# Banded attention with PSUM re-shared (three score buffers, single transpose and output banks), whole-width score matmuls, and the weight exponentials of the merge computed one pass earlier

## The chip, the cores and the metric

The kernel runs on all 8 cores of one Trainium2 chip. Each core takes one sequence of the batch (8 sequences of 8192 tokens) and does the whole layer for it; the cores exchange nothing. The metric is the device time of the slowest core in microseconds (us).

## The reference, cut to what matters

One decoder layer. Eight heads (group A) do causal attention over a window of 128 with sinks, eight heads (group B) do three dilated branches on shared q, k and v, merged by their softmax denominators. Then a projection, a residual add, a SwiGLU FFN and a final norm.

```python
DILATED_BRANCHES = ((128, 1), (512, 4), (2048, 16))
...
    s = jnp.where(mask, s, -jnp.inf)
    m = jnp.max(s, axis=-1)
    p = jnp.exp(s - m[..., None])
    denom = jnp.sum(p, axis=-1)
    o = jnp.einsum('nkgbqs,nkbsd->nkgbqd', p, vw.astype(jnp.float32)) / denom[..., None]
    lse = m + jnp.log(denom)
...
    w = jax.nn.softmax(jnp.stack(lses, axis=0), axis=0)
    out = jnp.sum(w[..., None] * jnp.stack(outs, axis=0).astype(jnp.float32), axis=0)
...
    mixed = jnp.concatenate([rmsnorm(oa, g_out_a[l]), rmsnorm(ob, g_out_b[l])], axis=-1)
    x = x + jnp.einsum('bse,ed->bsd', mixed, w_o[l])
    h = rmsnorm(x, g_ffn[l])
    act = jax.nn.silu(jnp.einsum('bsd,df->bsf', h, w_gate[l])) * jnp.einsum('bsd,df->bsf', h, w_up[l])
    x = x + jnp.einsum('bsf,fd->bsd', act, w_down[l])
return rmsnorm(x, g_final)
```

Every block of 128 queries sees its own block of keys and the one before it (256 columns of scores). A branch with dilation 4 or 16 does this on every 4th or 16th token.

## The kernel before, in words

The program has three phases with a wait of all engines between them. Phase A (the input projection, `phase_a`) is not touched. Phase B is the attention, phase C is everything behind it. Each engine runs its own instruction stream, written out in the order of the Python loops; there is no scheduler, and semaphores alone order the engines against each other.

**Phase B.** The unit of work is a quad: four heads of one block of 128 queries. There are 512 of them, 128 of group A and 384 of group B (128 for each dilation, `dl` of 1, 4, 16), taken in groups of 16. For a quad n the engines do this:

- PE, `pe_scores(n)`: the masks are added by identity matmuls of 256 columns (4 with `mhi`, and in group B 4 more with `mlo`), then two score matmuls per head with 64 rows, one for the previous block (L687) and one for the own block (L689), into `sps`. Heads 0 and 2 use partitions 0 to 63, heads 1 and 3 use 64 to 127.
- DVE, `dve_max(n)`: two reductions give the negated maximum (L770).
- ACT, `act_exp(n)`: four exponentials from `sps` into `pb` (L741).
- PE, `pe_transposes(n)`: eight transposes of `pb` into `ptp` (L700).
- ACT or DVE copies `ptp` to `pts` (L749, L779): ACT three times in four, DVE the fourth.
- PE, `pe_pv(n)`: eight matmuls into `op` (L716, L718).
- DVE, `dve_copy_o(n)`: `op` to `usb` (L783), which SP stores to `usc`.

The engines run these with fixed lags: PE's iteration n is scores(n), transposes(n-2), pv(n-3), and ACT's is exp(n), copy(n-2). DVE's is max(n), copy(n-2) where it is DVE's, copy_o(n-4). PSUM has eight banks: four `sps` (two quads), two `ptp`, two `op`. Three waits of PE guard their reuse: scores(n) on exp(n-2), transposes(n) on the copy of n-2, and pv(n) on copy_o(n-2).

**Phase C.** A pass R does 256 tokens (two tiles t). Its 22 gate/up steps f (16 matmuls each into the four-deep ring `pg`; ACT does silu into `sg`, DVE multiplies into `actT`) are followed by four groups of 22 down matmuls into `pm`. The front of pass R+1 is split into stages 0 to 11 that are strewn between the steps f of pass R by the table `OFFS`. Stage 0 is the merge weights: DVE makes differences of maxima (`dve_weights`, L1165 to L1174) and POOL raises e to them (L1124, `ww`). Stage 1 is DVE's scaling of the attention output by these weights (`dve_scale_o`, L1181 to L1202), stages 2 to 4 sum, normalise and write `mx` (L1221), stage 5 is PE's transposes of `mx` (L992), stage 7 the output projection (L1002). POOL also makes every reciprocal root of the norms (`pool_rstd`, L1113 and L1116), in order with the powers. After the down groups DVE adds the residual (L1157) and scales the output (`dve_y`, L1236).

## Time and profile before

| | |
|---|---|
| median of 3 runs | 4825.5 us (4762.1 to 4962.14) |
| the profiled execution | 4762.6 us, its span 4761.6 us |
| cores in it | 4744.2 to 4761.6 us, granted clock 0.935 to 0.940 |
| phase A | 0 to 762 us |
| phase B, group A | 762 to 1078 us, 128 quads |
| phase B, group B | 1078 to 2119 us, 384 quads |
| phase C | 2119 to 4762 us, of which 68 us fill and 2575 us are 32 passes |

The profiled execution is the one to calculate against: it is as fast as the fastest of the three runs, and the median stands 63 us above it. All times of instructions below are of core 6, the slowest, in that execution. A row of the timeline gives the start, the length, engine, line, operation, what it writes and reads, how many instructions are merged in it, and in brackets how long the engine had been idle before it and on what.

### The profile page before, as it was taken

Reading aid. Unit: us, or ns where it says so; the run is one execution under the profiler, and the core shown is the slowest. Engines: PE = TensorE matmul, PEld = TensorE weight load, DVE = VectorE, ACT = ScalarE, POOL = GpSimd, SP = SyncE. Lnnn points to the kernel's source line nnn. Section 1 sums busy time; section 2 is a strip of 40 time slices with the busy share of each in tenths; the row PEclk is TensorE's granted clock in tenths of the full one; section 3 lists DMA queues with packets and bytes.
Section 4 is the critical chain, followed back from the end, with each engine's and each line's share of the span. In section 5 each row is a group of like instructions: output and inputs, shape, how many; then the busy total and the mean of one; then the engine's idle time right before and its main releaser. Section 6 shows DMA issues by size and latency. Waiting matters only on the chain.

```text
span 4761.6 us, 97708 instructions; the slowest of 8 cores (4744.2 to 4761.6 us)
## 1 busy us (share of the span) xinstructions
PE 3964.9 (83%) x34609; PEld 2702.5 (57%) x34800; DVE 2157.7 (45%) x4395; ACT 1994.6 (42%) x4217; POOL 729.1 (15%) x664
## 2 busy tenths in 40 slices
PE   5888897777888888875989898989888988898888
PEld 2444444555666666653656666656666666566666
DVE  3343445776666666653333333333433333433332
ACT  3323335887788788762222222222222222222222
POOL 1111110000000000002222212131313131213120
PEclk9889999999999999987989899989899999999999
DMA  6767653343333333125212111111111111111110
GB/s 215 225 218 237 187 180 100 111 148 103 101 94 103 101 101 95 44 82 196 73 37 72 37 65 44 59 50 59 50 56 53 55 54 55 55 55 55 52 57 19
DMA packets 271210, 447.11 MB, mean 94 GB/s; under 512 B 30224, under 2 KB 180368, under 8 KB 267664
## 3 DMA queue, kind: packets, MB, share of 16 engines
q1 hardware_dynamic: 270736, 440.84, 28.9%
q8 instruction: 292, 4.78, 0.4%
q14 instruction: 182, 1.49, 0.1%
HBM read 280.71 MB, written 160.07 MB: 93 GB/s over the span
## 4 chain that ended last, share of the span: by engine, by line
PE 52%; issue 14%; ACT 11%; DVE 8%; POOL 7%; DMA 5%; SPq 3%; DVEq 0%; ACTq 0%; POOLq 0%
PE pg L1020 17%; PE pm L1034 13%; PE mm L279 6%; ACT pb L741 5%; POOL ww L1124 5%; PE pm L1002 4%; ACT pts L749 4%; DVE usb L770 4%; PE sps L674 2%; PE sps L677 2%; PE sps L687 2%; PE sps L689 1%; PE op L716 1%; DMA vsc<-vp 1%; DMA wcs<-w_down 1%
## 5 line engine op out<-in xcount | busy, mean ns | idle before, releaser
L741 ACT ACTIVATE pb<-sps,usb 128x256 bf16<-128x256 f32 (+1 forms) x2048 | 788.6, 475 | 250.9 <-DVE usb L770 249.2
L1020 PE MATMUL pg<-h2T,Wg 128*128 128x256 bf16 x5632 | 792.8, 288 | 116.5 <-DVE actT L1246 110.5
L770 DVE TENSOR_REDUCE usb<-sps 128x2 f32<-128x512 f32 (+1 forms) x1024 | 637.2, 665 | 467.0 <-PE sps L689 466.6
L1020 PE MATMUL pg<-h2T,Wu 128*128 128x256 bf16 x5632 | 771.2, 282 | 0.0
L1091 ACT ACTIVATE sg<-pg 128x256 f32<-128x256 f32 x704 | 266.8, 381 | 1059.9 <-PE pg L1020 780.0
L1020 PEld LDWEIGHTS pg<-h2T,Wg 128*128 128x128 bf16 x5632 | 576.2, 103 | 233.9 <-issue 124.8
L1020 PEld LDWEIGHTS pg<-h2T,Wu 128*128 128x128 bf16 x5632 | 572.6, 102 | 86.4
L1034 PE MATMUL pm<-Wd,actT 128*128 128x512 bf16 x2752 | 604.4, 379 | 3.4
L1246 DVE TENSOR_TENSOR actT<-pg,sg 128x256 bf16<-128x256 f32 x704 | 294.9, 423 | 658.7 <-ACT sg L1091 648.4
L1124 POOL TENSOR_TENSOR ww<-et,dw 128x40 f32<-128x40 f32 x64 | 432.9, 6765 | 333.5 <-DVE dw L1174 333.5
L279 PE MATMUL mm<-hT,Wp 128*128 128x512 bf16 x1744 | 436.3, 407 | 35.4 <-ACT Wp L122 21.6
L1157 DVE TENSOR_TENSOR x<-pm,x 128x512 f32<-128x512 f32 x256 | 177.2, 692 | 622.9 <-PE pm L1034 500.5
L1034 PEld LDWEIGHTS pm<-Wd,actT 128*128 128x128 bf16 x2816 | 274.2, 98 | 324.8
L674 PE MATMUL sps<-mhi,b_idb 128*128 128x256 bf16 (+1 forms) x2048 | 422.1, 271 | 25.6 <-DMA kt<-qkt 12.8
L749 ACT ACTIVATE pts<-ptp 128x1024 bf16<-128x1024 bf16 (+1 forms) x384 | 389.5, 1015 | 0.0
L716 PE MATMUL op<-vt,pts 128*128 128x65 bf16 x1872 | 176.3, 193 | 208.4 <-ACT pts L749 200.2
L677 PE MATMUL sps<-mlo,b_idb 128*128 128x256 bf16 (+1 forms) x1536 | 342.4, 268 | 0.0
L279 PEld LDWEIGHTS mm<-hT,Wp 128*128 128x128 bf16 x1792 | 182.5, 103 | 259.3 <-issue 114.2
L700 PE MATMUL ptp<-b_idb,pb 128*128 128x128 bf16 x3920 | 311.8, 222 | 0.2 <-issue 0.2
L1054 ACT ACTIVATE mx<-x 128x1024 bf16<-128x1024 f32 x64 | 67.6, 1057 | 554.0 <-DVE x L1157 554.0
L1113 POOL TENSOR_SCALAR cst<-cst 128x1 f32<-128x1 f32 x256 | 49.2, 192 | 1634.0 <-ACT u L1054 826.3
L700 PEld LDWEIGHTS ptp<-b_idb,pb 128*128 128x128 bf16 x3920 | 223.2, 98 | 109.6 <-issue 84.0
(87 smaller groups left out, 4385.4 us busy)
## 6 DMA issues: line engine op xcount, KB each, us to landing
u<-usc SPq DMA_DIRECT2D x64, 1056.0 KB, 7.4
usc<-usb SPq DMA_DIRECT2D x24, 2112.0 KB, 8.8
xt<-x SPq DMA_DIRECT2D x64, 512.0 KB, 7.7
x<-x SPq DMA_DIRECT2D x64, 512.0 KB, 4.3
y<-x SPq DMA_DIRECT2D x64, 512.0 KB, 2.9
qkt<-ob SPq DMA_DIRECT2D x144, 128.0 KB
usc<-usb SPq DMA_DIRECT2D x32, 528.0 KB, 5.5
vt<-vsc SPq DMA_DIRECT2D x16, 1040.0 KB, 10.7
```

The costliest lines, as they stand in the source:

```text
L279: ins = pe.matmul(out, lhsT=lhsT, rhs=rhs, start=(k == 0), stop=(k == 7))
L674: pe.matmul(out, lhsT=idb_t[:], rhs=mhi[:, mi, k0:256], start=(j == 0), stop=False, skip_group_check=True)
L677: pe.matmul(out, lhsT=idb_t[:], rhs=mlo[:, mi, k0:256], start=False, stop=False, skip_group_check=True)
L700: ins = pe.transpose(out=ptp[n % 2][:, hi, c:c + 128], in_=pb[n % NP][:, hi, c:c + 128], identity=idb_t[:])
L741: act.activation(out=pb[n % NP][:, hi, k0:256], in_=sps[2 * (n % 2) + hi % 2][:, hi // 2, k0:256], func=AF.Exp, scale=1.0, bias=usb[G % 2] ...
L749: act.activation(out=pts[n % NPS][:, :, k0:256], in_=ptp[n % 2][:, :, k0:256], func=AF.Copy).then_inc(s_pta, 1)
L770: dve.tensor_reduce(out=usb[G % 2][:, u, half:4:2, 65:66], in_=sps[2 * (n % 2) + half][:, :, k0:256], axis=mybir.AxisListType.X, op=ALU.ma ...
L1020: ins = pe.matmul(pg[n % NPG][:, w, :], lhsT=W[:, k, f * 128:(f + 1) * 128], rhs=h2T[:, k, :], start=(k == 0), stop=(k == 7))
L1034: ins = pe.matmul(pm[g % NPM][:, :], lhsT=actT[:, f, (t % 2) * 128:(t % 2 + 1) * 128], rhs=Wd[:, f, half * 512:(half + 1) * 512], start=(f ...
L1091: act.activation(out=sg[n % 2][:], in_=pg[n % NPG][:, 0, :], func=AF.Silu).then_inc(s_sg, 1)
L1124: pool.tensor_tensor(out=ww[i][:].rearrange("p b h -> p (b h)"), in0=et[:], in1=dw[i][:].rearrange("p b h -> p (b h)"), op=ALU.pow).then_i ...
L1246: dve.tensor_tensor(out=actT[:, f, :], in0=pg[n % NPG][:, 1, :], in1=sg[n % 2][:], op=ALU.mult).then_inc(s_act, 1)
```

## The change: what it does

In phase B the eight PSUM banks are shared out as six `sps` (three quads), one `ptp` and one `op`. The guards follow: scores(n) waits for exp(n-3), transposes(n) for the copy of n-1, pv(n) for copy_o(n-1). The lags of the loops (`LT`, `LV`, `LO`) keep their values. The copies of `ptp` change hands: DVE takes three in four, ACT the fourth. The three key buffers `kt` become one tensor, so that the previous and the own block can be read by one access of 256 columns and one matmul per head, wherever their slots are neighbours in the right order; otherwise the two matmuls stay.

In phase C stage 0 leaves the table. It is done for pass R+2 during the down matmuls of pass R (DVE between the residual adds, POOL around the final `pool_rstd`), and once more ahead of the loop; the other stages get new places, the two tiles 5 steps apart in place of 4. The loads of `u` and `x` for pass 1 are issued ahead of the load of `Wd`.

```diff
-            NP, NPS, NSS, LT, LV, LO = 4, 3, 3, 2, 3, 4
+            NSQ, NPT, NOP, NP, NPS, LT, LV, LO = 3, 1, 1, 4, 3, 2, 3, 4
-            kt = [sb("kt%d" % i, [128, 2, 2048], BF16) for i in range(3)]
+            kt = sb("kt", [128, 2, 3, 2048], BF16)
+            kflat = kt[:].rearrange("p i s t -> p i (s t)")
-            sps = [ps("sps%d" % i, [128, 2, 256], F32) for i in range(4)]
-            ptp = [ps("ptp%d" % i, [128, 4, 256], BF16) for i in range(2)]
-            op_full = [ps("op%d" % i, [128, 512], F32) for i in range(2)]
+            sps = [ps("sps%d" % i, [128, 2, 256], F32) for i in range(2 * NSQ)]
+            ptp = [ps("ptp%d" % i, [128, 4, 256], BF16) for i in range(NPT)]
+            op_full = [ps("op%d" % i, [128, 512], F32) for i in range(NOP)]
             def pt_on_dve(n):
-                return n % 4 == 3
+                return n % 4 > 0
                 for half in range(2):
-                    if n >= 2:
-                        pe.wait_ge(s_exp, 4 * (n - 2) + 2 * half + 2)
+                    if n >= NSQ:
+                        pe.wait_ge(s_exp, 4 * (n - NSQ) + 2 * half + 2)
-                    if pex:
-                        prev = kt[pslot][p0:p0 + 64, kci, poff:poff + dl * 127 + 1:dl]
-                        pe.matmul(out[:, hi // 2, 0:128], lhsT=q, rhs=prev, start=False, stop=False,
-                                  skip_group_check=True)
-                    ins = pe.matmul(out[:, hi // 2, 128:256], lhsT=q, rhs=cur, start=False, stop=True,
-                                    skip_group_check=True)
+                    if pex and dl == 16 and g % 3:
+
+                        ins = pe.matmul(out.rearrange("p (b c) -> p b c", b=2), lhsT=q,
+                                        rhs=kt[p0:p0 + 64, kci, pslot:pslot + 2, off:off + dl * 127 + 1:dl],
+                                        start=False, stop=True, skip_group_check=True)
+                    elif pex and (pslot == g % 3 or g % 3):
+
+                        k0 = pslot * 2048 + poff
+                        ins = pe.matmul(out, lhsT=q, rhs=kflat[p0:p0 + 64, kci, k0:k0 + dl * 255 + 1:dl],
+                                        start=False, stop=True, skip_group_check=True)
+                    else:
...
             def pe_transposes(n):
                 pe.wait_ge(s_exp, 4 * n + 4)
-                if n >= 2:
-                    pe.wait_ge(*pt_copied(n - 2))
+                if n >= NPT:
+                    pe.wait_ge(*pt_copied(n - NPT))
...
                 pe.wait_ge(*pt_copied(n))
-                if n >= 2:
-                    pe.wait_ge(s_o, n - 1)
+                if n >= NOP:
+                    pe.wait_ge(s_o, n - NOP + 1)
...
-            OFFS = (0, 2, 4, 5, 7, 9, 10, 12, 13, 15)
+            OFFS = (1, 3, 4, 6, 8, 9, 11, 12, 14)
             BEHIND = {21: [(10, 0), (10, 1), (11, 0), (11, 1)]}
             for st_i, off in enumerate(OFFS):
                 for tt in range(2):
-                    BEHIND.setdefault(off + 1 + 4 * tt, []).append((st_i, tt))
+                    BEHIND.setdefault(off + 5 * tt, []).append((st_i + 1, tt))
...
                 for R in range(NR):
                     for f in range(22):
                         for s, t in stages(f, R + 1):
                             pool_stage(s, t)
+                    if R + 2 < NR:
+                        pool_stage(0, 2 * R + 4)
                     for t in (2 * R, 2 * R + 1):
                         if t >= 2:
                             pool.wait_ge(s_y, t - 1)
                         pool_rstd(st[6 + t % 2], t + 1, D, s_zsq, s_zms, s_zrstd)
+                    if R + 2 < NR:
+                        pool_stage(0, 2 * R + 5)
...
                 for half in range(2):
                     dve_add_x1(t, g_down(t, half), half)
+                if R + 2 < NR:
+                    dve_stage(0, t + 4)
                 dve_add_x1(t + 1, g_down(t + 1, 0), 0)
                 dve_y(t)
+                if R + 2 < NR:
+                    dve_stage(0, t + 5)
                 dve_add_x1(t + 1, g_down(t + 1, 1), 1)
```

How the streams stand is best seen at three places. The names in brackets are semaphores: `b_pv` counts pv, `b_o_copied` counts copy_o, `b_exp` the exponentials, `b_scores0` and `b_scores1` the score matmuls of the two halves. First DVE in phase B, group B, before: four quads, with one copy of `ptp` among them.

```order
L770 TENSOR_REDUCE usb0<-sps2 128x2 [waits b_scores0]
L770 TENSOR_REDUCE usb0<-sps3 128x2 [waits b_scores1]
L783 COPY usb0<-op1 128x4x65 [waits b_pv]
L770 TENSOR_REDUCE usb0<-sps0 128x2 [waits b_scores0]
L770 TENSOR_REDUCE usb0<-sps1 128x2 [waits b_scores1]
L783 COPY usb0<-op0 128x4x65 [waits b_pv]
L770 TENSOR_REDUCE usb0<-sps2 128x2 [waits b_scores0]
L770 TENSOR_REDUCE usb0<-sps3 128x2 [waits b_scores1]
L779 COPY pts1<-ptp1 128x1024 [waits b_transposed,b_pv]
L783 COPY usb0<-op1 128x4x65 [waits b_pv]
```

The same in the changed kernel, whose lines are 12 further down.

```order
L782 TENSOR_REDUCE usb0<-sps4 128x2 [waits b_scores0]
L782 TENSOR_REDUCE usb0<-sps5 128x2 [waits b_scores1]
L791 COPY pts0<-ptp0 128x1024 [waits b_transposed,b_pv]
L795 COPY usb1<-op0 128x4x65 [waits b_pv]
L782 TENSOR_REDUCE usb0<-sps0 128x2 [waits b_scores0]
L782 TENSOR_REDUCE usb0<-sps1 128x2 [waits b_scores1]
L795 COPY usb1<-op0 128x4x65 [waits b_pv]
L782 TENSOR_REDUCE usb0<-sps2 128x2 [waits b_scores0]
L782 TENSOR_REDUCE usb0<-sps3 128x2 [waits b_scores1]
L791 COPY pts2<-ptp0 128x1024 [waits b_transposed,b_pv]
L795 COPY usb1<-op0 128x4x65 [waits b_pv]
```

The order in a quad is kept (maxima, copy of `ptp`, copy of `op`), the copy of `ptp` now stands in three quads of four, and every `op` copy reads the one bank. Second, PE at the seam of transposes and pv in group B, before.

```order
L687 MATMUL sps1<-kt1,qt1 128x128
L689 MATMUL sps1<-kt2,qt1 128x128
L700 MATMUL ptp0<-b_idb,pb0 128x128 [waits b_exp,b_pt_copied_act]
L700 MATMUL ptp0<-b_idb,pb0 128x128 x7
L716 MATMUL op1<-vt1_2,pts0 128x65 [waits b_pt_copied_dve,b_o_copied]
L718 MATMUL op1<-vt1_2,pts0 128x65
```

And in the changed kernel, with the first matmul of the next scores.

```order
L693 MATMUL sps3<-kt,qt0 128x256
L712 MATMUL ptp0<-b_idb,pb0 128x128 [waits b_exp,b_pt_copied_dve]
L712 MATMUL ptp0<-b_idb,pb0 128x128 x7
L728 MATMUL op0<-vt2_2,pts1 128x65 [waits b_pt_copied_dve,b_o_copied]
L730 MATMUL op0<-vt2_0,pts1 128x65
L728 MATMUL op0<-vt2_2,pts1 128x65
L730 MATMUL op0<-vt2_0,pts1 128x65
L728 MATMUL op0<-vt2_2,pts1 128x65
L730 MATMUL op0<-vt2_0,pts1 128x65
L728 MATMUL op0<-vt2_2,pts1 128x65
L730 MATMUL op0<-vt2_0,pts1 128x65
L675 MATMUL sps4<-mhi,b_idb 128x256 [waits b_exp]
```

Nothing has moved against its neighbours; the semaphores are the same, and the counts that they wait for are those of the text above. Third, POOL at the end of a pass of phase C, before (`cst6` and `cst7` are the final norm's, `ww` the powers).

```order
L1113 TENSOR_SCALAR cst6<-cst6 128x1 [waits c_y_scaled,c_final_square]
L1116 TENSOR_TENSOR cst6<-cst6,mhalf 128x1 [waits c_final_mean_square]
L1113 TENSOR_SCALAR cst7<-cst7 128x1 [waits c_y_scaled,c_final_square]
L1116 TENSOR_TENSOR cst7<-cst7,mhalf 128x1 [waits c_final_mean_square]
L1124 TENSOR_TENSOR ww0<-et,dw0 128x40 [waits c_o_scaled,c_differences]
L1124 TENSOR_TENSOR ww1<-et,dw1 128x40 [waits c_o_scaled,c_differences]
```

And after.

```order
L1136 TENSOR_TENSOR ww0<-et,dw0 128x40 [waits c_o_scaled,c_differences]
L1125 TENSOR_SCALAR cst6<-cst6 128x1 [waits c_y_scaled,c_final_square]
L1128 TENSOR_TENSOR cst6<-cst6,mhalf 128x1 [waits c_final_mean_square]
L1125 TENSOR_SCALAR cst7<-cst7 128x1 [waits c_y_scaled,c_final_square]
L1128 TENSOR_TENSOR cst7<-cst7,mhalf 128x1 [waits c_final_mean_square]
L1136 TENSOR_TENSOR ww1<-et,dw1 128x40 [waits c_o_scaled,c_differences]
```

One power has moved ahead of the final norm's two roots, the other stays behind them, and both now belong to the pass after the next.

## Rows read from the trace of the kernel before

**Rows 1.** Busy time by stretch (length, engines busy, granted clock, DMA).
```profile
762.00:1078.00 316.00, 222.78 (x3527) 161.67 (x3528) 227.64 (x415) 279.47 (x608) 0.00 (x0) 0.96 0.41 120
1078.00:2119.00 1041.00, 894.29 (x11812) 646.82 (x11810) 662.72 (x1254) 822.66 (x1825) 0.00 (x0) 0.99 0.29 89
...
2187.00:4761.60 2574.60, 2222.26 (x15938) 1586.98 (x16064) 932.79 (x2136) 645.45 (x1391) 604.45 (x562) 0.93 0.16 55
```

**Rows 2.** The same for L783: 16 quads each: group A, dl 1, dl 16.
```profile
850.60:889.40 38.80, 6.70 (x16) 1.00 0.38 113
1337.50:1380.30 42.80, 6.71 (x16) 1.00 0.62 178
...
1426.10:1471.80 45.70, 6.71 (x16) 1.00 0.15 49
```

**Rows 3.** The timeline in group A.
```profile
902.92 0.19 PE L716 MATMUL op<-vt,pts 128*128 128x65 bf16 x1
...
904.20 1.29 DVE L770 TENSOR_REDUCE usb<-sps 128x2 f32<-128x512 f32 x2
904.87 1.04 ACT L749 ACTIVATE pts<-ptp 128x1024 bf16<-128x1024 bf16 x1
...
906.16 0.19 PE L716 MATMUL op<-vt,pts 128*128 128x65 bf16 x1 [1.50 <-ACT pts L749]
```

**Rows 4.** The timeline in group B, scores of dilation 1.
```profile
1352.36 0.19 PE L716 MATMUL op<-vt,pts 128*128 128x65 bf16 x1
...
1354.08 1.29 DVE L770 TENSOR_REDUCE usb<-sps 128x2 f32<-128x512 f32 x2 [0.38 <-PE sps L689]
```

**Rows 5.** The timeline in group B, scores of dilation 4.
```profile
1901.32 0.19 PE L716 MATMUL op<-vt,pts 128*128 128x65 bf16 x1
...
1903.27 1.29 DVE L770 TENSOR_REDUCE usb<-sps 128x2 f32<-128x512 f32 x2 [0.76 <-PE sps L689]
```

**Rows 6.** The timeline in group B, scores of dilation 16.
```profile
1425.38 0.19 PE L716 MATMUL op<-vt,pts 128*128 128x65 bf16 x1
...
1427.84 1.29 DVE L770 TENSOR_REDUCE usb<-sps 128x2 f32<-128x512 f32 x2 [1.30 <-PE sps L689]
...
1429.04 0.68 DVE L779 COPY pts<-ptp 128x1024 bf16<-128x1024 bf16 x1
...
1429.64 0.42 DVE L783 COPY usb<-op 128x260 f32<-128x260 f32 x1
```

**Rows 7.** The timeline in group A, and the granted clock around it.
```profile
801.88 0.21 PE L716 MATMUL op<-vt,pts 128*128 128x65 bf16 x1 [0.18 <-issue]
...
803.98 1.29 DVE L770 TENSOR_REDUCE usb<-sps 128x2 f32<-128x512 f32 x2 [1.32 <-PE sps L689]
...
800.00:804.50 4.50, 4.31 (x47) 3.01 (x48) 2.15 (x4) 4.12 (x8) 0.00 (x0) 0.63 0.00 0
```

**Rows 8.** Who waited for whom in phase C (total, times, longest).
```profile
PE ctp L992 <- DVE mx L1221: 227.4, 31, 9.1
...
PE pg L1020 <- DVE actT L1246: 110.5, 32, 12.5
```

**Rows 9.** The timeline of one pass of phase C.
```profile
2990.61 18.94 PE L1034 MATMUL pm<-Wd,actT 128*128 128x512 bf16 x86
...
3018.12 1.04 PE L1020 MATMUL pg<-h2T,Wg 128*128 128x256 bf16 x8
...
3019.87 1.04 PE L1020 MATMUL pg<-h2T,Wg 128*128 128x256 bf16 x8
...
3022.20 0.21 DVE L1181 TENSOR_TENSOR lw<-u,ww 128x32 f32<-128x32 f32 x1 [4.60 <-POOL ww L1124]
...
3023.77 2.29 DVE L1202 TENSOR_TENSOR u<-u,ww 128x2048 f32<-128x2048 f32 x1
...
3028.94 6.76 POOL L1124 TENSOR_TENSOR ww<-et,dw 128x40 f32<-128x40 f32 x1 [6.84 <-DVE dw L1174]
...
3070.30 1.89 PE L1034 MATMUL pm<-Wd,actT 128*128 128x512 bf16 x8
```

More of the change, by code:

```diff
@@ L695, in pe_transposes @@
                 pe.wait_ge(s_exp, 4 * n + 4)
[L696 to L697 removed]
+                if n >= NPT:
+                    pe.wait_ge(*pt_copied(n - NPT))
                 for hi in range(4):
                     for c in range(key0(n), 256, 128):
[L700 removed]
+                        ins = pe.transpose(out=ptp[n % NPT][:, hi, c:c + 128], in_=pb[n % NP][:, hi, c:c + 128],
                                            identity=idb_t[:])
@@ L748, in act_copy_pt @@
                     act.wait_ge(s_pv, n - NPS + 1)
-                act.activation(out=pts[n % NPS][:, :, k0:256], in_=ptp[n % 2][:, :, k0:256],
+                act.activation(out=pts[n % NPS][:, :, k0:256], in_=ptp[n % NPT][:, :, k0:256],
                                func=AF.Copy).then_inc(s_pta, 1)
@@ L778, in dve_copy_pt @@
                     dve.wait_ge(s_pv, n - NPS + 1)
-                dve.tensor_copy(out=pts[n % NPS][:, :, k0:256], in_=ptp[n % 2][:, :, k0:256]).then_inc(s_ptd, 1)
+                dve.tensor_copy(out=pts[n % NPS][:, :, k0:256], in_=ptp[n % NPT][:, :, k0:256]).then_inc(s_ptd, 1)
             def dve_copy_o(n):
                 dve.wait_ge(s_pv, n + 1)
-                dve.tensor_copy(out=usb[n // 16 % 2][:, n % 16, :, 0:65], in_=op[n % 2]).then_inc(s_o, 1)
+                dve.tensor_copy(out=usb[n // 16 % 2][:, n % 16, :, 0:65], in_=op[n % NOP]).then_inc(s_o, 1)
             def dve_split_masks(g):
@@ L1143, in pool_program @@
                     pool_stage(s, t)
+                for t in (2, 3):
+                    pool_stage(0, t)
                 for R in range(NR):
@@ L1266, in dve_program @@
                     dve_stage(s, t)
+                for t in (2, 3):
+                    dve_stage(0, t)
                 for R in range(NR):
```

31 lines of the change are left out of this document (18 added, 13 removed).

## The prediction

> **What bounds the kernel now.** I read the stretches first [rows 1], then the pace of the quads [rows 2], then the timeline inside a quad [rows 3 to 6] and a pass [rows 9], and the table of waits for phase C [rows 8]. The sum is made against the profiled execution, 4762.6 us with a span of 4761.6; the median of the runs shown, 4825.5, lies 63 us above it, and I take the fast level as the one that a comparison sees.
>
> In phase B no engine is full. PE is busy 222.78 us for the 128 quads of group A (1.74 each) and 894.29 us for the 384 of group B (2.33 each) [rows 1], while a quad takes 38.80/16 = 2.42 us in group A, and 2.67 us for dilation 1 and 2.86 us for 16 [rows 2]; the 16 quads of dilation 4 between them run at the pace of dilation 16. What ends last in group A is ACT, busy 279.47 of 316 us, and in group B ACT and PE in turn. What the reader should see is that three engines overlap: each has its next input ready because every PSUM buffer has a twin.
>
> In phase C PE is the bound, with two holes in each pass: 227.4 us in 31 waits for `mx`, and 110.5 us in 32 waits for `actT` [rows 8]. Both come from the powers on POOL, 6.76 us each: DVE sits 4.60 us at stage 1 waiting for one [rows 9], the `pg` ring fills, and PE idles; and the second power, from 3028.94 to 3035.70, stands in POOL's queue ahead of the first tile's root, which `mx` needs. The granted clock is 0.93 over the passes [rows 1]: PE falls to its 1.2 GHz level around the holes.
>
> **Part 1, the single banks (phase B).** This is where I expect the time to be decided. pv(n-3) stands in PE's iteration n, and now waits for copy_o(n-4) where it waited for copy_o(n-5). DVE does copy_o(n-4) in its own iteration n, behind max(n) and behind its copy of n-2. And max(n) needs scores(n), which PE issues in the same iteration n, ahead of pv(n-3). So each engine's iteration has to be over before the other's starts. Queued on PE behind the waiting pv are the masks and scores of the next quad, and DVE waits for exactly those. The overlap of PE and DVE is gone, and a quad costs the loop around both:
>
> - pv to the start of the maxima. In group A 902.92 to 904.20 = 1.28 us [rows 3]; for dilation 1 1.72 us [rows 4], for 4 1.95 us [rows 5], for 16 2.46 us [rows 6]. PE's masks, scores and all gaps between are in it.
> - DVE from there: maxima to copy 1427.84 to 1429.04 = 1.20 us, copy to copy 0.60 us, copy_o itself 0.42 us [rows 6]. Where ACT has the copy (one quad in four) the 0.60 falls away, 0.45 on average. Together 2.07 us.
> - from the end of copy_o to pv. No row shows it; the nearest is ACT's copy, over at 904.87 + 1.04 = 905.91, with pv at 906.16 [rows 3], 0.25 us. It is at least 0, and DVE's handoff may be shorter; I take 0.25 and keep 0.1 for the range.
>
> Loops: 1.28 + 2.07 + 0.25 = 3.60 us in group A, 4.04, 4.27 and 4.78 us in group B. Against the pace now: +1.18, +1.37, +1.41 and +1.92 us, times 128 quads each: 151 + 175 + 180 + 246 = 752 us. Blocks that have no previous block are narrower and lose less; I take 735 us. If the handoff is 0.1 us the sum is 77 us less.
>
> The third score buffer hides nothing here. It lets scores(n) pass exp(n-3), but scores(n) isn't late for an exponential, it stands behind pv. The one `ptp` bank costs nothing more: transposes(n-2) wait for the copy of n-3, which DVE did in its previous iteration, before the copy_o that PE has already waited for; ACT's copy is about level with the loop. Moving copies from ACT to DVE adds 0.60 us to half of the quads, on the loop, and is in the sum; ACT, which it relieves, no longer sets the pace.
>
> **Part 2, the clock.** In the new loop PE stands still for some 2 us in every quad (a loop of 3.60 us with 1.74 us of work, 4.36 with 2.33). In the present trace, where the holes of group A reach 1.5 us [rows 3], PE falls to half clock now and then: in a stretch with a granted 0.63 pv to maxima takes 801.88 to 803.98 = 2.10 us [rows 7] against 1.28 us. So a quad at the low level costs 0.82 us more in group A. In group B I scale PE's part, 0.82/1.28 times the mean 2.04 = 1.3 us, an estimate. The low stretch was over after a few us, with the same pattern of holes around it, so I expect it to come and go. With 30% of the quads low: 0.3 x (128 x 0.82 + 384 x 1.3) = 181; group B has the fuller engine, so I take 160 us. The ends are 0 (never) and 604 us (always). The Trainium skill (TensorE: Matmul & The Clock Gate, "What's actually happening") says that the throttled state is the default and activity releases it, and this trace agrees as far as it goes: the low stretch lies among holes.
>
> **Part 3, one matmul per head.** It halves the score instructions but not the columns. Whether it gains depends on what paces strided reads: the step from dilation 1 to 16 adds 2.46 - 1.72 = 0.74 us for the same columns [rows 4, 6]. If that were the weight loads, which are halved, half of it and of the 0.23 us of dilation 4 would go: 128 x (0.37 + 0.12) = 62 us. A loss would need 256 columns to stream slower than two times 128, and no row has it. The mask matmuls with 256 columns run at the pace of their columns, so I take 0 and keep -60.
>
> **Part 4, the powers a pass ahead (phase C).** A pass takes 2990.61 to 3070.30 = 79.7 us [rows 9], 2574.6/32 = 80.5 us on average [rows 1]. The holes are (227.4 + 110.5)/31 = 10.9 us of it. The time at low clock comes back with them: 1 - 0.93 of the clock over 80 us is 11 us at half speed, of which PE works perhaps 6, which is 3 us lost. So up to 14 us a pass, 434 us in 31 passes, if nothing else comes late.
>
> What is late next: stage 1 keeps DVE from 3022.20 to 3023.77 + 2.29 = 3026.06, 3.9 us, without any wait [rows 9], and it now stands at f = 1 close behind the residual add and the output scaling. The `pg` ring covers four steps of 1.75 us (3018.12 to 3019.87). A down group takes 18.94/4 = 4.7 us; what follows is laid out from that. The power for t+4 stands ahead of the final root on POOL: DVE's differences come after the second residual add, some 8.5 us ahead of the next pass, the power ends about 0.8 us ahead of it, then the root lets `dve_y(t)` go, and the last residual add, silu and `actT` of f = 0 follow about 3 us later than now. The ring hides that too, but `actT` of f = 2 then ends some 1 us after PE wants it. The second power ends near 12 us into the pass, ahead of the first tile's root near 14 us. `mx` is ready near 16.5 us, where stage 5 at f = 8 asks for it. I allow 3 us a pass for such holes: 14 - 3 = 11 us, times 31 = 340 us gained. Ends: 434 (no hole) and 150 us (a new hole of 9 us). The moved loads at the start can hold DVE until `u` for pass 1 is in; that is 0 to 10 us, counted as 0.
>
> **The sum.** 4762.6 + 735 + 160 + 0 - 340 = 5318 us. I say 5310.
>
> **The rivals.**
>
> - *The single banks are free, and only phase C changes* (the other side). It decides at pv's wait: if copy_o(n-4) were done before PE gets to pv(n-3), the pace would stay at that of [rows 2], or a little better with ACT relieved. Then 4762.6 - 340 = 4420 us. For it: DVE is busy only 662.72 of 1041 us. Against it: the order of the streams, which makes DVE's copy follow maxima that follow PE's scores of the same iteration. It needs the loop to add less than 340/512 = 0.66 us a quad to come out even; the sum has 1.44. The same page of the Trainium skill ("HAM oscillation") tells of a kernel in which a second PSUM buffer gave nothing more; Perfetto Trace Analysis ("Identifying Performance Opportunities") says that a gap that repeats can mean too little PSUM for the next tile. The rows here can't settle it, since `op` has its twin in them. Chance 0.05.
> - *The clock stays low through phase B.* that the low stretch in the rows is short speaks against it; that it comes already with smaller holes speaks for it. 4762.6 + 735 + 604 - 340 = 5760 us. Chance 0.07.
> - *Phase C gains little*, since DVE, held at `dve_y` by the power, hands its lateness on to stage 1 and `mx`: 4762.6 + 735 + 160 - 150 = 5510 us. Chance 0.12.
> - *The merged matmul isn't used*, where slots aren't neighbours (one span in three), or doesn't matter: 0 either way, inside the forecast.
> - The forecast, 5310 us: chance 0.76.
>
> **How the numbers follow.** The low end takes the short handoff (-77), the whole of part 3 (-60), little low clock (-60 of the 160) and some more of phase C (-30): 5090. The high end takes half clock for two quads in three (+240): 5550, which takes in the third rival. Outside lie the first two rivals and the corners. A measurement of this kernel can tell about 2% (95 us) from no change. Faster by over 2% is the first rival alone, 0.04 of its 0.05; within 2% is what is left of it and a coming together of all small terms, 0.02; slower is 0.94.
>
> **What would show it.** Phase B: PE idle in every quad until `op`'s copy, so a row "PE op L728 <- DVE usb L795" with some 500 waits of about 2 us (PE's masks follow), and its mirror, DVE maxima waiting for PE's scores about 500 times; a pace near 3.6, 4.0, 4.3, 4.8 us; a granted clock under 0.95; score matmuls of dilation 16 that take twice as long and are half as many. Phase C: the waits of PE for `mx` and `actT` down from 338 to under 100 us, no DVE wait for `ww`, a pass near 69 us, clock near 1. Wrong would make it: a pace in group A below 3 us (the loop is not closed), or an unchanged pass.

## The result, and the profile after

The changed kernel takes 5238.5 us (median of 4 runs, 5231.0 to 5493.4), against a lowest of 4762.0 before. The ratio is 1.095, with a 95% interval of 1.081 to 1.108. Runs in which the cores of one die show a lower clock than the others are left out of this ratio and of all comparisons below. The profiled execution took 5241.6 us, with a span of 5240.5 on core 0 and 5207.7 to 5240.5 over the cores; the other two undisturbed runs took 5235.5 and 5231.0.

The loss is the sum of a larger loss and a gain. By stretch (the columns are length, busy time of PE, PE's weight loads, DVE, ACT and POOL with the number of instructions, granted clock, DMA share and GB/s):

```profile
762.00:1258.00 496.00, 281.65 (x3125) 176.66 (x3124) 274.69 (x492) 235.35 (x562) 0.00 (x0) 0.80 0.26 75
1258.00:3021.00 1763.00, 1180.30 (x10515) 742.33 (x10513) 767.08 (x1433) 660.00 (x1615) 0.00 (x0) 0.71 0.18 52
...
3090.00:5240.50 2150.50, 2120.47 (x16058) 1523.71 (x16055) 920.02 (x2136) 629.97 (x1391) 601.04 (x562) 1.00 0.19 65
```

Against [rows 1]: group A takes 496 us where it took 316, group B 1763 where it took 1041, 902 us more together, and the granted clock of phase B has fallen from 0.96 and 0.99 to 0.80 and 0.71. The 32 passes of phase C take 2150.5 us where they took 2574.6, 424 us less, at a full clock. 902 less 424, and 1 us in what lies between, is the 479 us of the two profiled executions.

**Phase B.** The pace of 16 quads, by the `op` copies of DVE (now L795), for group A and for dilations 1, 4 and 16:

```profile
890.40:950.60 60.20, 6.71 (x16) 0.80 0.27 77
1692.70:1761.80 69.10, 6.71 (x16) 0.81 0.41 111
1761.90:1837.90 76.00, 6.70 (x16) 0.75 0.11 34
1837.90:1919.10 81.20, 6.71 (x16) 0.66 0.06 21
```

That is 3.76, 4.32, 4.75 and 5.08 us a quad, where [rows 2] had 2.42, 2.67 and 2.86 (for dilation 16). Each lies above the loop that was worked out for a full clock (3.60, 4.04, 4.27, 4.78), and each stands at a clock well below 1. (DVE copies `op` four quads behind its maxima, so the last quads of each row already have the scores of the next stretch beside them.) The table of waits of phase B names who waits for whom (total, times, longest):

```profile
ACT pb L753 <- DVE usb L782: 1354.6, 508, 7.2
...
DVE usb L782 <- PE sps L693: 780.8, 360, 3.2
PE op L728 <- DVE usb L795: 718.1, 468, 1.9
...
DVE usb L782 <- PE sps L700: 218.3, 87, 3.7
DVE usb L782 <- PE sps L687: 208.2, 64, 3.6
...
PE op L730 <- DVE usb L795: 53.1, 43, 1.9
```

These are the loop: PE's pv waits for DVE's copy of `op` (468 times in L728, and 43 times in L730 for the quads without a previous block, 511 in all), and DVE's maxima wait for PE's scores (360 + 87 + 64, again 511 times; L687 and L693 are the merged matmuls, L700 the others). Each waits for the other once in every quad. What overlap is left is PE's transposes, which run beside DVE's maxima: PE stands still for 1.5 us of the 2.2 us that DVE works. ACT, which ended last in group A before, idles more than either. The timeline of group A shows the loop closing:

```profile
906.65 0.21 PE L728 MATMUL op<-vt,pts 128*128 128x65 bf16 x1 [1.51 <-DVE usb L795]
...
908.75 1.29 DVE L782 TENSOR_REDUCE usb<-sps 128x2 f32<-128x512 f32 x2 [2.24 <-PE sps L693]
...
909.96 0.68 DVE L791 COPY pts<-ptp 128x1024 bf16<-128x1024 bf16 x1
910.56 0.42 DVE L795 COPY usb<-op 128x260 f32<-128x260 f32 x1
911.12 0.19 PE L728 MATMUL op<-vt,pts 128*128 128x65 bf16 x1 [1.51 <-DVE usb L795]
...
912.39 1.29 DVE L782 TENSOR_REDUCE usb<-sps 128x2 f32<-128x512 f32 x2 [1.41 <-PE sps L693]
```

The second pv starts at 911.12, and the copy that it waited for ends at 910.56 + 0.42 = 910.98. The handoff from DVE to PE is 0.14 us, not the 0.25 us that ACT's row in [rows 3] suggested. From this pv to the next maxima are 1.27 us, against 1.28 before [rows 3]: that term carried over as it was. The quad ahead of it took 911.12 - 906.65 = 4.47 us, since PE's part of it, 906.65 to 908.75 = 2.10 us, ran at the low clock, as in [rows 7]; the rest is DVE's 1.21 + 0.60 + 0.42 and the handoff. The next rows show the clock falling, in a quad of dilation 4.

```profile
1793.33 0.19 PE L728 MATMUL op<-vt,pts 128*128 128x65 bf16 x1 [1.92 <-DVE usb L795]
...
1793.79 0.27 PE L675 MATMUL sps<-mhi,b_idb 128*128 128x256 bf16 x1
...
1794.49 0.42 PE L675 MATMUL sps<-mhi,b_idb 128*128 128x256 bf16 x1
...
1795.78 0.69 DVE L782 TENSOR_REDUCE usb<-sps 128x2 f32<-128x512 f32 x1 [2.60 <-PE sps L693]
```

PE had stood still for 1.92 us. The same mask matmul takes 0.27 us before and 0.42 us after the clock has dropped to its 1.2 GHz level in mid-quad, and pv to maxima becomes 2.45 us, where the same stretch had 1.95 us at 2.4 GHz [rows 5].

**Phase C.** The waits of PE over the passes, to be held against [rows 8]:

```profile
PE pg L1032 <- DVE actT L1264: 20.9, 33, 3.8
...
PE ctp L1004 <- DVE mx L1239: 0.4, 1, 0.4
```

DVE's wait for the powers at stage 1, before and after:

```profile
DVE lw L1181 <- POOL ww L1124: 307.0, 62, 6.3
...
DVE lw L1199 <- POOL ww L1136: 3.0, 1, 3.0
```

And one pass, to be held against [rows 9]:

```profile
4016.14 19.16 PE L1046 MATMUL pm<-Wd,actT 128*128 128x512 bf16 x88
...
4027.41 6.76 POOL L1136 TENSOR_TENSOR ww<-et,dw 128x40 f32<-128x40 f32 x1 [16.37 <-DVE dw L1192]
...
4040.20 6.76 POOL L1136 TENSOR_TENSOR ww<-et,dw 128x40 f32<-128x40 f32 x1
...
4041.88 0.20 DVE L1199 TENSOR_TENSOR lw<-u,ww 128x32 f32<-128x32 f32 x1
...
4083.31 6.85 PE L1046 MATMUL pm<-Wd,actT 128*128 128x512 bf16 x31
```

The 337.9 us of waits have become 21.3 us. A pass is 4083.31 - 4016.14 = 67.2 us. The power at 4040.20 still runs when DVE starts the scaling at 4041.88, and DVE doesn't wait for it: it is for the pass after the next.

### The profile page after: what moved, and what is told of

Read it like the earlier page. It is cut to its first block, busy times and chain, and to the rows that moved or that the text cites. A ratio compares the mean times of both kernels' runs of the same rounds, so it can differ in the third digit from the quotient of the medians.

```text
span 5240.5 us, 94507 instructions; the slowest of 8 cores (5207.7 to 5240.5 us)
## 1 busy us (share of the span) xinstructions
PE 4213.2 (80%) x33104; PEld 2750.6 (52%) x33104; DVE 2297.3 (44%) x4651; ACT 1772.8 (34%) x3961; POOL 725.6 (14%) x664
## 4 chain that ended last, share of the span: by engine, by line
PE 65%; DVE 14%; issue 12%; DMA 5%; POOL 1%; SPq 1%; ACT 1%; DVEq 1%; POOLq 0%; ACTq 0%
PE pg L1032 20%; PE pm L1046 12%; PE sps L675 6%; PE mm L279 6%; PE sps L678 5%; DVE pts L791 4%; PE pm L1014 4%; DVE usb L782 3%; DVE usb L795 3%; PE sps L693 3%; PE op L728 3%; PE ptp L712 2%; PE op L730 2%; PE sps L687 1%; DMA vsc<-vp 1%
## 5 line engine op out<-in xcount | busy, mean ns | idle before, releaser
L728 PE MATMUL op<-vt,pts 128*128 128x65 bf16 x1872 | 204.4, 209 | 718.1 <-DVE usb L795 718.1
L1032 PE MATMUL pg<-h2T,Wg 128*128 128x256 bf16 x5632 | 731.4, 273 | 27.1 <-DVE actT L1264 20.9
L1032 PE MATMUL pg<-h2T,Wu 128*128 128x256 bf16 x5632 | 731.2, 273 | 0.0
L1032 PEld LDWEIGHTS pg<-h2T,Wg 128*128 128x128 bf16 x5632 | 544.7, 98 | 121.8 <-issue 39.9
L675 PE MATMUL sps<-mhi,b_idb 128*128 128x256 bf16 (+1 forms) x2048 | 569.4, 332 | 23.5 <-DMA kt<-qkt 13.0
L1032 PEld LDWEIGHTS pg<-h2T,Wu 128*128 128x128 bf16 x5632 | 551.8, 98 | 64.5
L728 PEld LDWEIGHTS op<-vt,pts 128*128 128x128 bf16 x1872 | 153.4, 107 | 805.2 <-issue 805.1
L678 PE MATMUL sps<-mlo,b_idb 128*128 128x256 bf16 (+1 forms) x1536 | 482.4, 340 | 0.0
L712 PE MATMUL ptp<-b_idb,pb 128*128 128x128 bf16 x3920 | 408.6, 265 | 13.5 <-ACT pts L761 12.5
L712 PEld LDWEIGHTS ptp<-b_idb,pb 128*128 128x128 bf16 x3920 | 299.3, 119 | 219.8 <-issue 219.5
```

Of the source, the lines that this page charges most:

```text
L675: pe.matmul(out, lhsT=idb_t[:], rhs=mhi[:, mi, k0:256], start=(j == 0), stop=False, skip_group_check=True)
L678: pe.matmul(out, lhsT=idb_t[:], rhs=mlo[:, mi, k0:256], start=False, stop=False, skip_group_check=True)
L712: ins = pe.transpose(out=ptp[n % NPT][:, hi, c:c + 128], in_=pb[n % NP][:, hi, c:c + 128], identity=idb_t[:])
L728: pe.matmul(op[n % NOP][:, hi, :], lhsT=pts[n % NPS][:, hi, 0:128], rhs=vt[br][pslot][:, pu, vh * 65:(vh + 1) * 65], start=True, stop=False)
L1032: ins = pe.matmul(pg[n % NPG][:, w, :], lhsT=W[:, k, f * 128:(f + 1) * 128], rhs=h2T[:, k, :], start=(k == 0), stop=(k == 7))
```

## The experiments

All kernels of this part but b_only and c_oldtable have the phase C of the changed kernel. Where phase B is the old one (c_only, c_oldtable), phase C stands 12 lines higher. Each time is that of the profiled execution.

| kernel | `sps`/`ptp`/`op` (quads, banks) | copies of `ptp` by DVE | lag of the `op` copy | phase B us, clock | total us |
|---|---|---|---|---|---|
| before | 2/2/2 | 1 in 4 | 4 | 1357, 0.96/0.99 | 4762.6 |
| changed | 3/1/1 | 3 in 4 | 4 | 2259, 0.80/0.71 | 5241.6 |
| c_only | 2/2/2 | 1 in 4 | 4 | 1356, 0.99 | 4344.2 |
| b_only | 3/1/1 | 3 in 4 | 4 | 2258, 0.73 | 5663.6 |
| banks222 | 2/2/2 | 1 in 4 | 4 | 1356, 0.98 | 4334.9 |
| op1 | 2/2/1 | 1 in 4 | 4 | 2072, 0.77 | 5054.5 |
| pt1 | 2/1/2 | 1 in 4 | 4 | 1442, 0.97 | 4443.8 |
| lag3 | 3/1/1 | 3 in 4 | 3 | 1327, 0.95 | 4315.5 |
| fill20 | 3/1/1 | 3 in 4 | 4 | 2028, 0.99 | 5010.8 |
| split_new | 2/2/2 | 3 in 4 | 4 | 1261, 0.98 | 4243.3 |
| dve_all | 2/2/2 | all | 4 | 1166, 0.99 | 4157.0 |

**The two halves apart.** The kernel before with the whole change of phase C and nothing of phase B (c_only), and with the whole change of phase B and nothing of phase C (b_only); the first lines of each stand here.

```diff
-            OFFS = (0, 2, 4, 5, 7, 9, 10, 12, 13, 15)
+            OFFS = (1, 3, 4, 6, 8, 9, 11, 12, 14)
+                    if R + 2 < NR:
+                        pool_stage(0, 2 * R + 4)
...
-            NP, NPS, NSS, LT, LV, LO = 4, 3, 3, 2, 3, 4
+            NSQ, NPT, NOP, NP, NPS, LT, LV, LO = 3, 1, 1, 4, 3, 2, 3, 4
```

> The kernel before with the change of phase C alone (powers a pass ahead, new stage table, moved loads). Theory: the two parts of the change add up, phase C gives back what it gave in the changed kernel, 2643 - 2220 = 423 us, so 4762 - 423 = 4340 us, a pass near 67.2 us and no other change. Rival: phase C profits from the new phase B in some way (its DMA or clock state), then less than 423 us, 4400 or more.

> The kernel before with the change of phase B alone. Theory: phase B takes 2259 us in place of 1357, so 4762 + 902 = 5664 us, with granted clock about 0.74 in phase B. Rival: part of the loss belongs to phase C (the time at half clock carried over), then under 5600.

c_only took 4344.2 us and b_only 5663.6 us; the kernel before took 4770.8 us on the same chip. The stretches of c_only, its phase B and its passes:

```profile
766.40:2122.00 1355.60, 1116.79 (x15344) 808.36 (x15344) 890.30 (x1669) 1100.64 (x2433) 0.00 (x0) 0.99 0.32 96
...
2190.40:4343.20 2152.80, 2122.06 (x16064) 1524.44 (x16064) 919.69 (x2136) 629.72 (x1391) 601.02 (x562) 1.00 0.19 66
```

and of b_only:

```profile
763.20:3021.50 2258.30, 1462.60 (x13648) 920.27 (x13648) 1041.97 (x1926) 895.50 (x2177) 0.00 (x0) 0.73 0.20 58
...
3091.00:5662.50 2571.50, 2224.84 (x15938) 1588.26 (x16064) 932.80 (x2136) 644.95 (x1391) 604.18 (x562) 0.93 0.16 55
```

Both came where the plain sum put them (4340 and 5664). Against the 4770.8 us, -426.5 and +892.8 us make +466; the profiled executions of both together differ by 479, but from a kernel before that took 4762.6. Each phase keeps its length whatever stands in the other one: 2258.3 and 2259, 2152.8 and 2150.5. So the sum could be made phase by phase.

**The lag alone.** The changed kernel, with the `op` copy one iteration earlier.

```diff
-            NSQ, NPT, NOP, NP, NPS, LT, LV, LO = 3, 1, 1, 4, 3, 2, 3, 4
+            NSQ, NPT, NOP, NP, NPS, LT, LV, LO = 3, 1, 1, 4, 3, 2, 3, 3
```

> The changed kernel with one number changed: DVE copies the output of quad n-3 in its iteration n, not of n-4 (LO from 4 to 3). The banks, the split of the copies and the merged score matmuls stay. Theory (the loop is closed by the single output bank together with the lag): pv(n-3) waits for a copy that DVE did one iteration earlier, PE and DVE overlap again, the pace falls to what DVE needs, 1.21 + 0.45 + 0.42 plus small gaps = 2.3 to 2.5 us in group A and 2.5 to 2.9 us in group B, phase B 1250 to 1350 us, all in all 4230 to 4340 us, clock in phase B back over 0.95. Rival 1 (the one bank for transposed weights is the cause): pace stays over 3.3 us, over 4900 us. Rival 2 (DVE is overloaded by the copies it took over): pace over 3 us in group A.

It took 4315.5 us, 926 us less than the changed kernel, by one constant, with the same instructions in the same banks. Phase B and the largest wait for a bank that is left:

```profile
769.20:2096.00 1326.80, 1105.10 (x13648) 758.68 (x13648) 1041.07 (x1926) 884.71 (x2177) 0.00 (x0) 0.95 0.33 98
```

```profile
PE ptp L712 <- ACT pts L761: 173.0, 128, 1.9
```

With a lag of 3, the copy that pv(n-3) needs is the one that DVE did in its iteration n-1, before the maxima of n, and the loop is open. So a single output bank isn't slow as such; what closes the loop is the bank together with a copy that DVE issues in the same iteration, behind maxima that need PE's scores of that iteration. Group A came to 2.56 us a quad, a little above the 2.3 to 2.5 expected: the single `ptp` bank makes PE wait for ACT's copy in each quad in which ACT has it (128 times, 173 us). What the single banks still cost with the loop open is seen against split_new below, which has the same split and all banks in pairs: 1327 against 1261 us of phase B.

**One bank at a time.** The old split of the copies and the new phase C, with two of everything and with `op` or `ptp` single.

```diff
-            NSQ, NPT, NOP, NP, NPS, LT, LV, LO = 3, 1, 1, 4, 3, 2, 3, 4
+            NSQ, NPT, NOP, NP, NPS, LT, LV, LO = 2, 2, 2, 4, 3, 2, 3, 4   # banks222
+            NSQ, NPT, NOP, NP, NPS, LT, LV, LO = 2, 2, 1, 4, 3, 2, 3, 4   # op1
+            NSQ, NPT, NOP, NP, NPS, LT, LV, LO = 2, 1, 2, 4, 3, 2, 3, 4   # pt1
-                return n % 4 > 0
+                return n % 4 == 3                                        # all three
```

> Phase C as changed, banks and split of the copies as before; against the kernel with phase C alone it differs in the merged score matmuls only. Theory: the columns set the pace, so 4344 us within 15 us, and a quad of dilation 16 takes as long as before. Rival: weight loads of strided queries paced the score matmuls, then up to 62 us less, 4280 us. Other rival: a strided read of 256 columns streams slower, more than 4360 us.

> Phase C as changed and merged score matmuls, but in phase B two quads of scores, two banks for transposed weights, and the copies split as before; only the output keeps one bank (lag 4). Theory: the loop is closed all the same. It costs 1.27 + 1.21 + 0.15 + 0.42 + 0.14 = 3.2 us in group A and 3.6, 3.9, 4.4 us in group B, 1930 us, plus about 200 us of half clock: 2130 us in phase B, 5110 us in all. Rival 1 (the bank for transposed weights is the cause): near 4340 us. Rival 2 (the copies moved to DVE are most of the loss): under 4700 us.

> Phase C as changed, merged score matmuls, two quads of scores, two output banks, copies split as before; only the transposed weights have one bank. Theory: this bank alone closes no loop, since the copy that transposes(n-2) wait for belongs to the iteration before; as ACT is the bound and its copies come late, it costs 0.1 to 0.2 us a quad, 50 to 100 us over the kernel with phase C alone (4344): 4390 to 4440 us. Rival: one bank is one bank, and it closes the loop like the output bank: 4900 us or more.

banks222 took 4334.9 us. It differs from c_only by the merged score matmul alone, and has its phase B to the tenth:

```profile
757.70:2113.30 1355.60, 1113.47 (x13648) 738.04 (x13648) 890.18 (x1670) 1099.50 (x2433) 0.00 (x0) 0.98 0.32 96
```

op1 took 5054.5 us, 55 us less than expected. Its phase B, and the wait of the closed loop:

```profile
760.00:2832.00 2072.00, 1410.13 (x13648) 893.35 (x13648) 893.24 (x1670) 1121.07 (x2433) 0.00 (x0) 0.77 0.21 63
```

```profile
PE op L728 <- DVE usb L795: 603.9, 467, 1.9
```

pt1 took 4443.8 us, just over the top of what was expected. Its phase B, and the wait for the one `ptp` bank:

```profile
756.20:2198.40 1442.20, 1090.64 (x13648) 748.06 (x13648) 900.70 (x1670) 1103.72 (x2433) 0.00 (x0) 0.97 0.30 90
```

```profile
PE ptp L712 <- ACT pts L761: 334.1, 313, 2.2
```

The single `op` bank alone costs 2072 - 1356 = 716 us of phase B, the low clock that comes with it (0.77) included, the single `ptp` bank alone 86 us. The first is what closes the loop. The second is a real cost which inside the closed loop hardly shows (12.5 us in 25 waits of PE in the changed kernel), and which comes back as soon as the loop is open (lag3). From op1 to the changed kernel are another 187 us: DVE's 0.6 us copy now stands on the loop in three quads of four instead of one, which is 256 x 0.60 = 154 us, an estimate from [rows 6], and the lower clock (0.73 in b_only against 0.77) can have the rest. That step also takes `sps` from two quads to three and `ptp` to one bank; no run has the third score buffer apart.

**The clock by itself.** The changed kernel with 20 idle matmuls of 128 columns in every quad, behind the transposes, into the score bank of the next quad before its masks overwrite it. They compute nothing that is used and add work to PE.

```diff
+            def pe_fill(n):
+                if NSQ <= n + 1 < NQ:
+                    pe.wait_ge(s_exp, 4 * (n + 1 - NSQ) + 4)
+                    for j in range(20):
+                        pe.matmul(sps[2 * ((n + 1) % NSQ)][:, j % 2, 0:128], lhsT=idb_t[:], rhs=idb_t[:], start=True,
+                                  stop=True, skip_group_check=True)
...
                         pe_transposes(n - LT)
+                    pe_fill(n)
```

> The changed kernel with 20 idle matmuls of 128 columns per quad on PE, right behind the transposes, that is in the hole ahead of pv. They write zeros and ones into the scores bank that the next quad starts afresh, so the output is the same. Theory (half clock is a cost of its own on top of the loop, about 200 us): PE has no hole, the granted clock in phase B goes from 0.73 to over 0.95, the quads run at the loop's full-clock length of 3.5 us in group A and 3.9, 4.2, 4.7 us in group B, phase B 2060 to 2100 us, in all 5040 to 5080 us, faster with 1.1 us more work per quad. Rival: the clock isn't the cost, the added matmuls lengthen the loop or change nothing, 5240 us or more.

It took 5010.8 us, 29 us below the range that was expected (phase B was to be 2060 to 2100 us), and 231 us less than the changed kernel, although PE has 10,180 matmuls more. Its phase B, the wait for `op`, and the idle matmuls with the pv behind them:

```profile
763.60:2791.30 2027.70, 1702.90 (x23828) 1307.35 (x23828) 1040.86 (x1926) 900.01 (x2177) 0.00 (x0) 0.99 0.21 65
```

```profile
PE op L728 <- DVE usb L804: 282.4, 462, 1.9
```

```profile
921.27 1.28 PE L739 MATMUL sps<-b_idb 128*128 128x128 bf16 x20
...
922.75 0.19 PE L728 MATMUL op<-vt,pts 128*128 128x65 bf16 x1 [0.20 <-DVE usb L804]
```

The matmuls lie in the hole; PE still waits for DVE's copy in 462 quads, now for 0.6 us at a time, so they don't lengthen the loop. Group A takes 3.50 us a quad, and the predicted loop with the measured handoff is 1.28 + 2.07 + 0.14 = 3.49. It holds quad by quad too. DVE's maxima in two neighbouring quads of group A, of dilation 16 and of dilation 1, where DVE has the copy of `ptp`:

```profile
927.86 1.29 DVE L791 TENSOR_REDUCE usb<-sps 128x2 f32<-128x512 f32 x2 [1.62 <-PE sps L700]
...
931.49 1.29 DVE L791 TENSOR_REDUCE usb<-sps 128x2 f32<-128x512 f32 x2 [1.41 <-PE sps L693]
...
1546.98 1.29 DVE L791 TENSOR_REDUCE usb<-sps 128x2 f32<-128x512 f32 x2 [2.61 <-PE sps L700]
...
1551.81 1.29 DVE L791 TENSOR_REDUCE usb<-sps 128x2 f32<-128x512 f32 x2 [2.61 <-PE sps L700]
...
1592.79 1.29 DVE L791 TENSOR_REDUCE usb<-sps 128x2 f32<-128x512 f32 x2 [1.85 <-PE sps L693]
...
1596.86 1.29 DVE L791 TENSOR_REDUCE usb<-sps 128x2 f32<-128x512 f32 x2 [1.85 <-PE sps L693]
```

They are 3.63, 4.83 and 4.07 us apart. The terms of the prediction, with 0.60 us for the copy and 0.14 us for the handoff, make 3.64, 4.82 and 4.08 us.

This splits the 902 us of phase B: 2028 - 1357 = 671 us are the closed loop at a full clock, 2259 - 2028 = 231 us are the clock.

**The split of the copies, where the loop is open.** Two of everything, with the changed kernel's split, and with all copies of `ptp` on DVE.

```diff
-                return n % 4 == 3     # banks222
+                return n % 4 > 0      # split_new
+                return True           # dve_all
```

> As the last one (all banks in pairs, merged matmuls, phase C changed), but DVE has three copies of transposed weights in four. Theory: with the loop open, the split is a gain: ACT's work per quad falls by 0.5 x 0.90 us, DVE's rises by 0.5 x 0.60 us to 2.1 us, and the pace goes from ACT's 2.4 to about 2.3 us in group A and from 2.67 / 2.86 to 2.4 / 2.65 us in group B: 60 to 90 us less than the kernel before it, 4255 to 4285 us. Rival: DVE becomes the bound with its waits, and the pace gets no better or worse: 4340 us or more.

> The kernel with all banks in pairs, three copies in four on DVE, merged matmuls and phase C as changed, timed in rounds against the kernel before: 4243 us again, a ratio near 0.89.

> As the kernel with all banks in pairs and three copies in four on DVE, but DVE has every copy of transposed weights and ACT only the exponentials. Theory: PE's waits for ACT's copy (112 us there) go, DVE needs 1.21 + 0.60 + 0.36 = 2.17 us a quad, the pace is 2.2 us in group A, 2.2 to 2.6 us in group B, 60 to 90 us less than 4243: 4150 to 4185 us. Rival: DVE at 2.2 us a quad is the bound with nothing to spare, its waits for scores show fully, and it stays at 4240 us or gets worse.

split_new took 4243.3 us, 12 us below its range; run again (split_new3) it took 4242.5 us at the lowest, a ratio of 0.891 to the kernel before (0.889 to 0.893). dve_all took 4157.0 us, inside its range, a ratio of 0.871 (0.869 to 0.873), with a lowest time of 4149.7 us against 4766.3 for the kernel before on the same chip. Phase B of split_new and of dve_all:

```profile
762.00:2023.30 1261.30, 1096.44 (x13648) 737.80 (x13647) 1026.87 (x1925) 886.63 (x2177) 0.00 (x0) 0.98 0.36 103
```

```profile
771.80:1937.50 1165.70, 1089.84 (x13648) 734.09 (x13648) 1090.05 (x2053) 786.47 (x2049) 0.00 (x0) 0.99 0.37 112
```

ACT's busy time in the second row is 786 us of 1166, where it was 279 of 316 in group A before [rows 1]. PE and DVE are busy 93% each. The same moves of copies that add to the loop when it is closed take 94 and then 96 us away when it is open: ACT's busy time was 1100 of 1356 us in banks222 and falls with each move. dve_all is the best kernel of the study, 13% faster than the kernel before.

**The merged score matmul.** dve_all with the two score matmuls per head of the kernel before.

```diff
-                    if pex and dl == 16 and g % 3:
...
-                    elif pex and (pslot == g % 3 or g % 3):
...
+                    if pex:
+                        pe.matmul(out[:, 0:128], lhsT=q, rhs=kt[p0:p0 + 64, kci, pslot, poff:poff + dl * 127 + 1:dl],
+                                  start=False, stop=False, skip_group_check=True)
+                    ins = pe.matmul(out[:, 128:256], lhsT=q, rhs=kt[p0:p0 + 64, kci, g % 3, off:off + dl * 127 + 1:dl],
+                                    start=False, stop=True, skip_group_check=True)
```

> The fastest kernel so far (pairs of banks, all copies on DVE, phase C as changed) with two score matmuls per head again. In it ACT no longer covers what PE does. Theory: the columns pace strided reads, and the merged form saves the 10 to 25 ns per quad that the timelines of the earlier runs show between first score and maxima, 5 to 13 us in 512 quads: 4157 to 4170 us. Rival: the gain of the merged form was only hidden under ACT in the earlier pair, and shows here, 4190 us or more.

It took 4163.4 and 4170.0 us, a ratio of 0.874 (0.870 to 0.878), against 4149.7 and 4157.0 us and 0.871 with the merged form. That is 13 us, at the top of what was expected. The intervals of the ratios overlap, so the totals alone don't tell it from nothing; in the two traces the time from the first to the last `op` copy of phase B is 1164 against 1152 us (medians of the 8 cores), and seven of the eight cores without the merged form are slower than any with it. A gain of some 13 us, 0.3%, is likely.

**The stage table.** c_only, with stages 1 to 9 left at their old steps, so that only the powers (and the loads of pass 1) have moved.

```diff
-            OFFS = (1, 3, 4, 6, 8, 9, 11, 12, 14)
+            OFFS = (3, 5, 6, 8, 10, 11, 13, 14, 16)
-                    BEHIND.setdefault(off + 5 * tt, []).append((st_i + 1, tt))
+                    BEHIND.setdefault(off + 4 * tt, []).append((st_i + 1, tt))
```

> The kernel before with phase C changed, but the stages 1 to 9 at the steps f where they were before (3 to 16, the tiles 4 steps apart); stage 0 alone is a pass ahead. Theory (the powers were the holes, the new table only fits the stages in): the pass has no hole of over 1 us, 67 to 68 us, 4340 to 4375 us in all. Rival: tiles 4 steps apart collide (DVE's 3.9 us of one tile's stage 1 with the other's chain), then a part of the holes stays and it takes 4400 us or more.

It took 4378.3 us, 3 us above the range of the main theory and 22 us below the rival's. The passes, and the hole that came back:

```profile
2190.90:4377.30 2186.40, 2115.94 (x16064) 1529.97 (x16064) 922.47 (x2136) 637.14 (x1391) 601.14 (x562) 1.00 0.19 64
```

```profile
PE ctp L992 <- DVE mx L1227: 59.4, 30, 2.3
```

2186.4 against the 2152.8 of c_only: the new steps are worth 34 us. They take away 59 us of waits, 2 us for `mx` in every pass, and bring back 21 us of waits for `actT`, of which c_oldtable has 0.3. The other 390 us come from the powers done ahead, with the loads of pass 1 moved, which no run has apart.

## Why the prediction was right, and where its sizes were off

5310 us was forecast with a range of 5090 to 5550, and 5241.6 was measured against the 4762.6 that the sum was made against. The direction and the mechanism in each phase were right; three of the sizes were off, of both signs, and partly cancelled.

- **The closed loop (part 1)** is what happened. It was 735 us in the sum, and is 671 us by fill20. The reasoning by order alone (DVE's copy of n-4 behind the maxima of n, these behind PE's scores of n, pv behind the copy) is borne out by lag3, where one lag opens the loop and 926 us go, and by op1, where the one output bank alone costs 716 us. The term that was mis-sized is the handoff: ACT's 0.25 us was taken, and the row of DVE is 0.14 us. 512 x 0.11 = 56 us less makes 679, within 8 us of what was measured, and fill20 has the single quads to 0.01 us. The end kept for the handoff (0.1 us, -77) held it. One sentence of this part was too strong: the overlap of PE and DVE was not gone, since PE's transposes still run beside the maxima. They lie outside the loop, so the sum is not touched.
- **The clock (part 2)** was 160 us in the sum and is 231 us. Held quad by quad against fill20 (start of the maxima to the next start, core 0), 163 of 511 quads are longer by the whole step, 32% where 30% was taken. The step is 0.83 us in group A, as predicted (0.82), and 1.25, 1.03 and 1.04 us for dilations 1, 4 and 16, where 1.3 was scaled up as an estimate. These quads make 167 us. The term that failed is one that the sum didn't have: another 111 quads ran low in part, as at 1793.33, and they add 65 us. The reading of the short low stretch in [rows 7] (it comes and goes) was right for the number of quads. The end "always" (604 us) was too dear for the same reason as the 1.3.
- **The merged matmul (part 3)** was put at 0, and is worth 0 where ACT sets the pace (banks222 has c_only's phase B) and some 13 us where it doesn't (dve_all against dve_all_two). The gain of up to 62 us that was kept in the range would have needed the weight loads to pace strided reads, and they don't: one matmul per head is used in 424 of the 468 quads that have a previous block, which is more than the two spans in three that were counted on, and the time from the first score matmul to the maxima fell by 2% or less.
- **The single `ptp` bank** was said to cost nothing in the loop, and little shows in the changed kernel (12.5 us of PE's waits). It isn't free as such: 86 us in pt1. The same holds for the split of the copies, which I counted as a cost on the loop (op1 to changed, +187 us with the clock) and which is a gain outside it.
- **The powers (part 4)** were put at 340 us and gave 424. A pass was to be near 69 us and is 67.2. The term that failed is the 3 us a pass allowed for new holes at `dve_y`, `actT` and `mx`: PE's waits are 21.3 us over all passes, 0.7 us a pass. The upper end, 434 us with no hole at all, was nearly reached. The 3 us a pass that the clock was to give back are there: PE's busy time over the passes fell from 2222 to 2120 us, 3.2 us a pass. The gain needs the new table for 34 us of it.
- **What it was to show**: the wait of pv for `op` was named with some 500 waits of 2 us, and is 511 of 1.51 us on average (718.1 + 53.1 us); its mirror on DVE was named with about 500 and has 511. The average is below 2 us because PE's transposes fill a part of DVE's turn. The clock stands under 0.95, DVE's wait for `ww` at stage 1 is 3 us in one wait, phase C is at clock 1. The merged matmuls of dilation 16 don't take twice as long: 0.65 us (L687) against 0.42 us for one of the two before (medians, 1800 to 1840 us and 1426 to 1470 us).

The rival on the other side, that the banks are free, needed DVE's copy to be done before PE came to pv. The 511 waits refute it. The rival by which phase C gains little is refuted by c_only. The rival by which the clock stays low all the time is refuted by the 237 quads of 511 that took no longer than in fill20. That 5241.6 lies as near to 5310 as it does is in part luck: 64 us too much for the loop, 71 us too little for the clock and 84 us too little for the gain of phase C partly cancel and leave 77 us.

Two of the statements of the Trainium skill that stood beside the prediction can be answered. The Trainium skill (TensorE: Matmul & The Clock Gate, "HAM oscillation") tells of a kernel in which double-buffering PSUM gave no further gain. Here the second output bank is worth 716 us of phase B where the bank is emptied a turn late (op1 against banks222), while with the copy a turn earlier a kernel with one bank (lag3) has a shorter phase B than one with two (banks222), 1327 against 1356 us, though with another split of the copies; with its own split and all banks in pairs (split_new) it is 1261 us. So in this kernel most of what the second bank is worth depends on when the bank is emptied. The Trainium skill (Perfetto Trace Analysis, "Identifying Performance Opportunities") says that a gap which repeats can mean too little PSUM for the next tile; the trace agrees, with a hole of 1.5 to 1.9 us in front of pv in quad after quad, and lag3 shows that it can be closed with no bank more.

## What to carry to other kernels

Before a buffer loses its twin, write down for each engine which iteration's work it does in one turn, and follow the new wait through the other engine's queue: if it comes back to something that stands behind the waiting instruction, the two engines run in turn, and a quad costs the sum of both instead of the longer. One earlier turn for the copy that empties the bank can open the loop: here it took 926 us off, and left 66 us of phase B against the kernel with the same split and all banks in pairs. And judge a split of work between engines only with the loop open: the same three copies in four that lengthened the closed loop were worth 92 us, and all four 178 us, once the banks were paired again.
